# Scores of the samples with 32 weight columns per chunk, and a later place for two heads' forget rows

### What does this kernel compute?

```python
# even: 8 heads; c_all are the summed forget logits
s = jnp.einsum('bqhd,bkhd->bhqk', qb, k_all).astype(jnp.float32)
s = s + cqb.transpose(0, 2, 1)[..., None] - c_keys
...
p = jax.nn.softmax(s, axis=-1).astype(v_all.dtype)
# odd: 8 heads, two maps c
s = jnp.einsum('bqhcd,bkhcd->bhcqk', qb, k_all).astype(jnp.float32)
...
p = jax.nn.softmax(s, axis=-1)
a = (p[:, :, 0] - lam * p[:, :, 1]).astype(v_all.dtype)
```

### Which lines change?

Each score matmul now takes only the 32 weight columns of its chunk that are not zero, and writes them to the 32 partitions of the bank that they belong to, with no accumulation. In the even mixer the requests for the forget rows of heads 2 and 3 move from behind sample 3's values to behind sample 7's.

```diff
                 values(s)
-                if s == 3 and not odd:
+                if s == NS - 1 and not odd:
                     sp_decay(sp, 2)
                     sp_decay(sp, 3)
...
                 for m in range(1 + odd):
-                    dst = bank(b, PAST + TS, m * (PAST + TS))
                     for i in range(CL):
-                        c = CL * m + i
-                        mm = nc.tensor.matmul(dst, qbd[:, c * P:(c + 1) * P], kts_s[:, c, :],
-                                              start=(i == 0), stop=(i == CL - 1))
+                        c, at0 = CL * m + i, m * (PAST + TS)
+                        mm = nc.tensor.matmul(ps[32 * i:32 * i + 32, b, at0:at0 + PAST + TS],
+                                              qbd[:, c * P + 32 * i:c * P + 32 * i + 32], kts_s[:, c, :], start=True, stop=True)
                 mm.then_inc(ssc_mm, 1)
```

### What does the profiler show before the change?

One profiled execution on the slowest core, in us unless ns is written; L12 is line 12 of the kernel. 1 busy time (PEld: TensorE's weight loads), 2 busy tenths in 40 slices (PEclk: granted clock), 3 DMA queues, 4 the chain that ended last, 5 costly groups with the idle time before them and its releaser, 6 DMA issues.

```text
span 2476.6 us, 36954 instructions
## 1 busy us (share of the span) xinstructions
PE 2388.7 (96%) x13679; PEld 2121.5 (86%) x13679; DVE 1627.3 (66%) x2664; ACT 1169.3 (47%) x2128; POOL 146.1 (6%) x218
## 2 busy tenths in 40 slices
PE   7999999999799999999999999999999899999998
PEld 5999987886687899987789998877878678999887
DVE  6777646676557777746687775564246868777555
ACT  4555435335355555534545553453235655555444
POOL 1000001100002000001000000110002320000000
PEclk9999999999999999999999999999999999999999
DMA  4333334412423333344423333343344142333335
GB/s 132 103 86 86 96 133 153 137 47 83 155 73 111 86 86 85 86 136 136 153 78 87 88 90 119 136 149 103 114 125 123 35 128 77 86 86 86 119 127 178
DMA packets 264113, 266.19 MB, mean 107 GB/s; under 512 B 26239, under 2 KB 216919, under 8 KB 263952
## 3 DMA queue, kind: packets, MB, share of 16 engines
q1 hardware_dynamic: 259344, 248.67, 32.9%
q0 software_dynamic: 4320, 14.27, 1.6%
q10 hardware_dynamic: 288, 1.10, 0.1%
HBM read 253.37 MB, written 10.63 MB: 107 GB/s over the span
## 4 chain that ended last, share of the span: by engine, by line
PE 81%; DVE 10%; issue 3%; ACT 2%; DMA 2%; POOL 1%; SPq 0%; DVEq 0%; ACTq 0%
PE ps L1032 13%; PE ps L1033 13%; PE ps L1034 13%; PE ps L1090 6%; PE ps L1092 5%; PE ps L1091 5%; PE ps L1505 3%; PE ps L1149 2%; PE ps L1507 2%; PE ps L1506 2%; PE ps L1151 2%; PE ps L1150 2%; PE ps L1025 2%; PE ps L2149 1%; DVE w_all L593 1%
## 5 line engine op out<-in xcount | busy, mean ns | idle before, releaser
L1032 PE MATMUL ps<-xb,w_all 128*128 128x320 f32 x2176 | 672.9, 309 | 9.6 <-ACT scratch L765 7.1
L1033 PE MATMUL ps<-xb,w_all 128*128 128x320 f32 x2176 | 672.4, 309 | 0.0
L1034 PE MATMUL ps<-xb,w_all 128*128 128x320 f32 x2176 | 672.4, 309 | 0.0
L593 DVE TENSOR_TENSOR w_all<-raw,w_all 128x1024 fp32r<-128x1024 f32 (+1 forms) x202 | 205.8, 1019 | 356.5 <-ACT w_all L603 196.8
L1032 PEld LDWEIGHTS ps<-xb,w_all 128*128 128x128 f32 x2176 | 408.4, 188 | 12.4 <-issue 12.4
L1033 PEld LDWEIGHTS ps<-xb,w_all 128*128 128x128 f32 x2176 | 408.4, 188 | 0.0
L1034 PEld LDWEIGHTS ps<-xb,w_all 128*128 128x128 f32 x2176 | 408.4, 188 | 0.0
L587 ACT ACTIVATE w_all<-raw 128x1024 fp32r<-128x1024 f32 (+1 forms) x202 | 180.5, 894 | 423.2 <-PE ps L1092 237.4
L696 DVE TENSOR_TENSOR w_all<-raw,w_all 128x512 fp32r<-128x512 f32 x364 | 251.6, 691 | 144.8 <-ACT w_all L689 143.8
L689 ACT ACTIVATE w_all<-raw 128x512 fp32r<-128x512 f32 x364 | 229.2, 630 | 182.4 <-PE ps L1034 138.8
L1090 PE MATMUL ps<-w_all 128*128 128x512 f32 x528 | 205.9, 390 | 0.9 <-DVE w_all L608 0.9
(11 more groups left out here) (391 smaller groups left out, 4106.4 us busy)
## 6 DMA issues: line engine op xcount, KB each, us to landing
raw<-in_w_ffn_out SPq DMA_DIRECT2D x176, 512.0 KB, 3.3
raw<-in_w_ffn_in SPq DMA_DIRECT2D x120, 512.0 KB, 4.8
gain<-in_w_ffn_in SPq DMA_DIRECT2D x56, 512.0 KB, 4.2
raw<-in_w_in_odd SPq DMA_DIRECT2D x56, 256.0 KB, 2.7
raw<-in_w_out_even SPq DMA_DIRECT2D x16, 512.0 KB, 3.5
raw<-in_w_out_odd SPq DMA_DIRECT2D x16, 512.0 KB, 3.5
raw<-in_w_in_even SPq DMA_DIRECT2D x24, 256.0 KB, 2.6
gain<-in_norm_g POOLq DMA_DIRECT2D x11, 512.0 KB, 6.4
```

The source lines that it names most:

```text
L593: return nc.vector.tensor_tensor(lo, raw[:, RAW[u][0], 0:n], hi.bitcast(F32), ALU.subtract)
L1032: nc.tensor.matmul(dst, wl, xh[:, k, :], start=fresh and k == 0, stop=False, skip_group_check=True)
L1033: nc.tensor.matmul(dst, wh, xl[:, k, :], start=False, stop=False, skip_group_check=True)
L1034: mm = nc.tensor.matmul(dst, wh, xh[:, k, :], start=False, stop=(k == HK - 1), skip_group_check=True)
```

### What were the times without the change?

| | |
|---|---|
| time, median of 3 (lowest, highest) | 2478.43 us (2478.39, 2481.84) |
| profiled execution, its own time | 2478.44 us |
| its span | 2476.6 us |
| TensorE busy in the span | 2388.7 us (96%) |
| VectorE / ScalarE busy | 1627.3 us (66%) / 1169.3 us (47%) |
| granted TensorE clock, mean | 0.995 |
| score matmuls of the samples (line 1746) | 192 passes |
| samples' part of the even mixer | about 635 to 671 us |
| samples' part of the odd mixer | about 1845 to 1888 us |

### What did the forecast say?

TensorE, busy 96% of the span, was taken to pass on the gains of the two sample stretches: 6.5 us in the even mixer and 4.3 us in the odd, together 10.8 us, giving 2467.6 us, range 2462 to 2474.

### Faster or slower?

Change in run time: +0.16%.

The changed kernel takes 2482.2 us (median of 20 runs, 2478.11 to 2489.36), the kernel before 2478.49 us beside it (20 runs, 2477.34 to 2483.71): a ratio of 1.0016, 95% interval 1.0009 to 1.0022. It is slower by 3.7 us, where 10.8 us less were forecast. The profiled execution is one of the longer ones, 2488.52 us with a span of 2486.7 us, so the differences read from it are larger than the median's.

A forecast was written before the change was run, and what follows sets the result against it.

The forecast's parts named there:

- The stall before sample 5 goes away: Even mixer: moving the forget-row requests removes 5.5 us of TensorE stall and about 1.5 us of cold passes; 6.5 us net.
- the 0.5 us taken back for it: Even mixer: deducted from the gain because the later-issued forget rows would land only just before their first read.
- The score passes do not pace the even stretch: Even mixer samples: score passes are not what paces the stretch, so shortening them was counted at nothing.
- Four chunks side by side: Odd mixer: chunks in different array columns overlap; sixteen score passes take 0.8 to 1.0 us, 1.2 us off TensorE per sample.
- The odd mixer gains 4.3 us: Odd mixer: DMA of keys soon sets the pace; 0.5 us gained at each of six samples, 1.3 us at the last.
- The strongest way to a slower kernel: Both mixers: drains, no overlap, late rows; 0.4 us for each of 16 samples, 5 us waiting; about 2484.5 us; slower 0.02.

### Why was the prediction wrong?

The main cause of the outcome: the narrow scores of the even mixer (32 weight columns per pass) took so much work off TensorE that its granted clock fell to half (0.50, 1.2 GHz) at the third sample and stayed there for about 44 us, through the samples and the start of the prompt. That ate the 8 us which the later requests gave, and more. With the requests moved and whole-array scores the kernel took 2471.65 us; narrow scores added in the even mixer alone made it 2479.9 us, and in both mixers 2482.2 us, while narrow scores in both, computed three times over, took 2472.33 us with the clock full through the even mixer's samples. The Trainium skill, page "TensorE: Matmul & The Clock Gate", section "What's actually happening", says that half rate is the default of this clock and that activity releases it. The traces agree on the two levels, 0.50 and 1.00, and on the direction: more work on TensorE kept it at 1.00. They do not show that a busy engine is enough: in the changed kernel it was busy 5.00 us of the stretch from 670 to 675 and the clock stayed at 0.50.

Point by point:

- *The stall before sample 5 goes away, 6.5 us with the cold passes (at half the clock) behind it.* Right, and slightly small: moving the requests alone shortened the even samples' part by 8.1 us (34.70 to 26.62) and the kernel from 2479.6 to 2471.65 us. The passes at half the clock behind the stall were undersized: they had been put at about 1.5 us, and the two rounds behind the stall took 4.75 and 3.85 us in the kernel before, against 3.05 us at the full clock, 2.5 us more. That the rows would still land in time was right: nothing waited for them, and the 0.5 us taken back for it was not lost.
- *The score passes do not pace the even stretch, so making them short does nothing there.* This is the step that failed. It holds at a full clock: a sample takes 3.05 us from transposes to transposes with whole scores (652.02 to 655.07, requests moved alone), and the same with narrow scores where added matmuls kept the clock full (653.32 to 656.37). But it left out that these passes were what kept the clock up. With short scores and the clock at half a sample takes 4.15 us (658.32 to 662.47): the product with the values grew from 1.08 to 1.76 us and the transposes from 0.6 to 1.06 us, and TensorE does both once in every sample's round. The term stood in the sum at nothing and measured a loss of about 8 us: 2479.9 us with narrow scores in the even mixer, 2472.12 us with narrow scores in the odd mixer instead, on one chip and both with the requests moved. The prediction spoke of cold passes only behind the stall that it removed, and assumed a full clock everywhere else.
- *Four chunks side by side, 0.8 to 1.0 us for sixteen passes.* Right in kind and a little high: 0.70 us where it was 2.13, three times as fast. The row it was taken from was misread: eight half-array passes in 0.72 us are 0.09 us each, against 0.13 us for a score pass at the full clock (2.13 us for sixteen), so two thirds and not under half. The Trainium skill, same page, section "Measured speedup vs the span model", has 2.38 times for three column tiles of 32; the trace goes the same way with four.
- *The odd mixer gains 4.3 us, with the key requests as the new pace: 0.5 us at each of six samples, 1.3 us at the last.* The pace was named rightly, the term was too large. With narrow scores in the odd mixer alone, 2472.12 us against 2471.65 us without, no gain can be measured; its part took 42.34 us instead of 42.99 in one trace. In that trace, against the kernel before, the last sample is 1.27 us shorter from its scores to the last turn (3.80 against 5.07), as forecast. But the five rounds from sample 2's scores to sample 7's are only 0.64 us shorter together (23.09 against 23.73), as waits of about 2 us for keys take back what the passes freed. And the start up to sample 2's scores is 1.36 us longer (15.45 against 14.09): the clock fell in a wait of 4.65 us for that sample's keys, and the passes behind it ran at half. These keys set the time whatever the scores cost: from the first transposes to those of sample 2 it took 10.91 us in the kernel before (1844.67 to 1855.58) and 10.83 us in the changed one (1851.62 to 1862.45). In the changed kernel's trace the clock fell in the later waits too, and the part took 45.72 us. That agrees with the medians of the two kernels with narrow scores in the even mixer (2482.2 us with the odd ones narrow too, 2479.9 without), but not with the pair above, where narrow scores in the odd mixer cost nothing.
- *The strongest way to a slower kernel: drains, no overlap, late rows, 2484.5 us.* The time came near it, but for none of these reasons. At the full clock a whole-array load behind narrow scores started 0.22 to 0.23 us late, and with the scores computed three times over the kernel changes form as often as the changed one and took 2472.33 us. The late rows were waited for by nothing.

The profiled pair adds up. The changed kernel is 10.1 us longer: it comes to the first key transposes of the even mixer 1.7 us later (637.26 against 635.54), which nothing of the change can explain (in the eight traces this start lies between 635.54 and 639.01); from there to a point in the prompt where both clocks are full (the half-array passes at 696.04, before at 688.86) it loses 5.5 us, though its stall is gone; and the odd part adds 2.8 us. The scatter of the times goes with the clock too: of the changed kernel's 20 runs the 13 with a mean granted clock of 0.988 or more took 2478.11 to 2482.95 us, the 7 with 0.987 or less 2484.52 to 2489.36 us.

What stays open: what TensorE must do for its clock to stay. The added matmuls and the repeated scores brought back time, passes and columns together, and no run parts these. Waits alone do not tell it either. In the kernel before, TensorE worked without a wait for DMA or another engine from 656.11 us, with whole-array scores, and the clock was back at about 663 us; in the changed kernel a wait of 0.66 us came in every round at half the clock, but it then worked without a wait from 667.20 to 679.75 us and the clock stayed at 0.50. It was also not tried whether narrow scores with a last sample filled as the others would beat the requests alone.

### What carries over to other kernels?

Work on TensorE that is off the critical path can still be what holds its clock; before taking it away in a stretch with many short waits, look at how busy the engine is left there, and at what the passes on the path cost at half the clock (here 1.1 us more per sample, 4.15 against 3.05, for score passes cut from 1.25 to 0.45 us). Test the parts of a change by themselves: here a gain of 8 us and a loss of 8 to 12 us went in as one, and the sum, 3.7 us, hid both. And an engine that is busy all the time may be only just ahead of a DMA: price the next limit, from the request to the landing, before counting the saved time for every round (here 0.13 us a round came out where 0.5 was counted).

### What did the runs show of the hardware that was not expected?

- The clock fell without a long wait. In the changed kernel TensorE waited 1.21 us and 0.57 us just ahead of the fall at about 643 us.
- Once down it stayed down: for 37 to 44 us in three kernels (the changed one, narrow scores with the requests as before, narrow scores in the even mixer alone) it stood at 0.50. In the changed kernel TensorE was busy 3.59 to 5.00 us of every full 5 us stretch of this time. In the kernel before it was back within about 7 us of the end of its stall, with 3.89 and 4.76 us busy in the two stretches of 5 us. At half the clock the same work fills more of the time, so the busy share looks healthy just when it is not.
- Useless work paid: with the narrow scores computed three times over, the kernel is 9.9 us faster than with them once (2472.33 against 2482.2 us).
